# Three PSUM banks for turned weights and a new order of query tiles in a forgetting attention

### What is the reference?

```python
def one_block(args):                       # 128 query rows, all heads
    qblk, cqblk, pblk = args
    s = jnp.einsum('bqhd,bkhd->bhqk', qblk, k, preferred_element_type=jnp.float32) * scale
    s = s + jnp.transpose(cqblk, (0, 2, 1))[..., None] - ck_t
    mask = k_pos[None, :] <= pblk[:, None]
    s = jnp.where(mask, s, -jnp.inf)
    p = jax.nn.softmax(s, axis=-1)
    return jnp.einsum('bhqk,bkhd->bqhd', p.astype(v.dtype), v)
```

### What was edited?

The tiles of a group come in the order long, short, long, short. A short tile has at most 512 keys, so the odd score slot needs one bank in place of two, and the bank that comes free is a third one for turned weights: a turn waits for the PL of three steps before. Two sums are inverted by one reciprocal, after the second tile's exponential. NEEDED lists how many tiles of a group must be normalised ahead of each step, and the scores ahead lie in steps 0, 1, 3 and 4 in both kinds of group.

```diff
-TILE_QT = ((7, 6, 1, 0), (5, 4, 3, 2))
+TILE_QT = ((7, 1, 6, 0), (5, 3, 4, 2))
+NEEDED = ((1, 3, 3, 3, 3, 3, 3, 4), (1, 3, 3, 4, 4, 4))
-AHEAD = ((0, 1, 3, 5), (0, 1, 2, 4))
+AHEAD = ((0, 1, 3, 4), (0, 1, 3, 4))
+def turned_bank(st):
+    return 1536 + 512 * (st % 3)
...
# GpSimd, attention()
-                    pool.wait_ge(S["inv_done"], t + 1)
+                    pool.wait_ge(S["inv_done"], t // 2 + 1)
...
# TensorE, turn_weights(g, i)
-            o, due = 2048 + 512 * (st % 2), 4 - first_column(g, i) // P
-            if i == 0 or due > 4 - first_column(g, i - 1) // P:
+            o, due = turned_bank(st), NEEDED[g % 2][i]
+            if i == 0 or due > NEEDED[g % 2][i - 1]:
                 pe.wait_ge(S["p_normed"], 4 * g + due)
-            if st > 1:
-                pe.wait_ge(S["p_lo"], st - 1)
+            if st > 2:
+                pe.wait_ge(S["p_lo"], st - 2)
...
# ScalarE, weights_hi(g, i), and VectorE, weights_lo(g, i)
-            o = 2048 + 512 * (st % 2)
+            o = turned_bank(st)
...
# VectorE, inverse(g, a)
-            dve.wait_ge(S["exp_done"], t + 1)
-            dve.reciprocal(RIN[:, t % 8:t % 8 + 1], SUMS[:, t % 8:t % 8 + 1]).then_inc(S["inv_done"], 1)
+            if a % 2:
+                dve.wait_ge(S["exp_done"], t + 1)
+                dve.reciprocal(RIN[:, t % 8 - 1:t % 8 + 1], SUMS[:, t % 8 - 1:t % 8 + 1]).then_inc(S["inv_done"], 1)
```

### What did one profiled run look like?

One profiled execution on the slowest core, in us unless ns is written; L12 is line 12 of the kernel. 1 busy time (PEld: TensorE's weight loads), 2 busy tenths in 40 slices (PEclk: granted clock), 3 DMA queues, 4 the chain that ended last, 5 costly groups with the idle time before them and its releaser, 6 DMA issues.

```text
span 3665.9 us, 48884 instructions
## 1 busy us (share of the span) xinstructions
PE 3313.7 (90%) x18144; PEld 2961.8 (81%) x18144; DVE 1484.4 (40%) x2225; ACT 1004.5 (27%) x1612; POOL 1115.0 (30%) x571
## 2 busy tenths in 40 slices
PE   8999997969999999985997788788869999999985
PEld 2249795969999999985997666555669999999985
DVE  2322727254344444345003377711143443444444
ACT  1112626043112122123112377611034121121222
POOL 0013131623333333332332255400223333333331
PEclk9999999989999999998998899988889999999997
DMA  8651112211111111111543444355111111111111
GB/s 299 235 199 41 45 40 78 67 40 40 46 40 46 46 40 46 41 40 42 180 152 99 117 118 122 90 167 160 63 34 40 46 40 46 40 46 46 40 46 54
DMA packets 108641, 294.90 MB, mean 80 GB/s; under 512 B 14240, under 2 KB 48416, under 8 KB 101392
## 3 DMA queue, kind: packets, MB, share of 16 engines
q1 hardware_dynamic: 93936, 244.51, 21.5%
q10 hardware_dynamic: 14624, 49.34, 4.0%
HBM read 253.98 MB, written 39.83 MB: 80 GB/s over the span
## 4 chain that ended last, share of the span: by engine, by line
PE 65%; DVE 7%; SPq 4%; ACT 3%; issue 3%; DMA 2%; POOL 0%; DVEq 0%; ACTq 0%; POOLq 0%
PE PS L538 60%; SPq L426 3%; DVE TN L1233 1%; DVE HL L1242 1%; DVE PL L1595 1%; PE PS L719 1%; SPq L433 1%; DVE NEGM L1581 1%; DVE OT L1606 1%; PE PS L704 1%; PE PS L703 1%; ACT PX L1107 1%; ACT T L1116 1%; PE PS L731 1%; ACT PY L1107 0%
## 5 line engine op out<-in xcount | busy, mean ns | idle before, releaser
L474 POOL TENSOR_TENSOR WH<-WRAW,ZERO 128x1024 fp32r<-128x1024 f32 x214 | 407.5, 1904 | 2286.2 <-ACTq L865 1217.8
L538 PE MATMUL PS<-HH,WH 128*128 128x342 f32 (+1 forms) x3384 | 756.6, 332 | 102.9 <-DVE HL L1242 95.2
L538 PE MATMUL PS<-HL,WH 128*128 128x342 f32 (+1 forms) x3384 | 754.8, 331 | 0.0
L538 PE MATMUL PS<-HH,WL 128*128 128x342 f32 (+1 forms) x3384 | 750.8, 330 | 0.0
L538 PEld LDWEIGHTS PS<-HH,WH 128*128 128x128 f32 x3384 | 600.0, 190 | 117.5 <-issue 69.9
L538 PEld LDWEIGHTS PS<-HL,WH 128*128 128x128 f32 x3384 | 605.4, 190 | 0.2
L538 PEld LDWEIGHTS PS<-HH,WL 128*128 128x128 f32 x3384 | 603.8, 190 | 1.9
L477 POOL TENSOR_TENSOR WL<-WRAW,WH 128x1024 fp32r<-128x1024 f32 x214 | 545.1, 2547 | 16.8
L1459 DVE SCALAR_TENSOR_TENSOR FC<-FU,FCW,FC 128x1026 f32<-128x1026 f32 x96 | 242.4, 2525 | 593.2 <-ACT FC L969 593.2
L538 PE MATMUL PS<-AH,WH 128*128 128x342 f32 (+1 forms) x1152 | 257.9, 332 | 23.3 <-DVE AL L1477 23.3
L964 ACT ACTIVATE FU<-PS 128x1026 f32<-128x1026 f32 x96 | 98.9, 1030 | 583.1 <-PE PS L538 583.0
(11 more groups left out here) (268 smaller groups left out, 4025.8 us busy)
## 6 DMA issues: line engine op xcount, KB each, us to landing
WRAW<-in_wstream SPq DMA_DIRECT2D x214, 512.0 KB, 3.5
MWA<-in_mod_w SPq DMA_DIRECT2D x28, 1024.0 KB, 4.8
MWB<-in_mod_w SPq DMA_DIRECT2D x28, 1024.0 KB, 4.9
KB<-in_cache_k SPq DMA_DIRECT2D x32, 512.0 KB, 5.5
VB<-in_cache_v SPq DMA_DIRECT2D x32, 512.0 KB, 5.3
Q<-q_split SPq DMA_DIRECT2D x48, 256.0 KB
K<-k_split SPq DMA_DIRECT2D x48, 256.0 KB
out_kv<-STG ACTq DMA_DIRECT2D x16, 545.0 KB, 3.0
```

Source lines behind the costliest of these rows:

```text
L474: pool.tensor_tensor(WH[:, u, :], WRAW[:, u, :], ZERO[:].broadcast_to([P, UNIT]), ALU.add).then_inc(hi.sem, 1)
L538: mm = pe.matmul(PS[:, o:o + hi - lo], lhs(n), rhs[:, k, lo:hi], start=first and n == 0 and m == 0, stop=last and n == len(kts) - 1 and m ...
```

### How long did it take before?

| | |
|---|---|
| time, median of 3 | 3669.93 us (3667.1 to 3671.19) |
| profiled execution | 3667.35 us, span 3665.9 us |
| PE busy in the span | 3313.7 us (90%) |
| DVE busy | 1484.4 us (40%) |
| ACT busy | 1004.5 us (27%) |
| POOL busy | 1115.0 us (30%) |
| window 2100 to 2120 us (attention): PE, DVE, ACT, POOL busy | 16.49, 15.92, 14.03, 9.81 us of 20 |

### Did it help?

The kernel now needs 0.81% more time.

| | before | after |
|---|---|---|
| time, median | 3669.43 us (4 runs) | 3699.16 us (4 runs) |
| ratio to before, 95% interval | | 1.0081 (1.0064 to 1.0099) |
| span of the profiled execution | 3665.9 us | 3699.2 us |

The account below looks back on a forecast made before the run. In the prompt's attention, about 300 of 3669.93 us, no engine was taken as full; TensorE waits on splits. Gains of 27 and 5 us less a 6 us stall save about 26 us: 3644 us, between 3626 and 3661.

Parts of the forecast that it names:

- a stall of 0.4 us at that turn: Next group's second turn, needing tile 6 normalised after the pair's inverse: some 0.4 us stall, 6 us lost in 16 pairs.
- 5 us of gain: VectorE in the attention: 64 of 128 reciprocals of 162 ns go, 10 us, counted as 5 since VectorE isn't full.
- 27 us from the third bank: TensorE's turns start one step earlier; about 0.55 us gained at each of 50 waits for a split, 27 us.
- two long maxima would not stand together: Alternating long and short tiles keeps two long maxima and exponentials from standing together ahead of a split; no size given.
- The way to the other side: Weighings wait as long as turns did, tile 6's late normalisation stands in full: 27 us added, 3697 us; slower had chance 0.05.
- the late pass: GpSimd's normalisation of tile 6 after the pair's inverse; in the slower case its full 1.66 us counts in 16 pairs.

### Why was the prediction wrong?

**Main cause.** The change made the kernel 30 us slower because tile 6, now scored third in place of second and inverted together with tile 0, is normalised too late for the second turn of its group. TensorE waited 22.5 us for it in all, 1.48 us in a pair of groups, and its matmuls were busy 18.4 us longer (270.20 against 251.81 us for the same 1536), mostly since the clock fell to half behind these waits: 72.0 us of the attention ran at half clock, 31.7 before. With a reciprocal for each tile the time fell from 3699.16 to 3676.67 us; with GpSimd's pass over that tile cut from 896 to 128 columns, which leaves the rest unnormalised, to 3673.59; with both to 3664.47 us, below the 3670.47 of the kernel before measured with them.

**The step that failed first: a stall of 0.4 us at that turn, 6 us in 16 pairs.** The place was named and the pass was sized right (1.66 us forecast, 1.68 measured), but the stall was laid out without a working, and the wait was 1.48 us. What was missed is what starts the pass. Tile 6's sum was ready at 2140.11 us; the reciprocal for two tiles came 1.13 us later, behind tile 0's exponential and a PL on VectorE. With a reciprocal for each tile this wait measured 0.40 us, so the pairing is what the 0.4 left out. The saved reciprocals were counted as 5 us of gain. Giving them back cost VectorE 8.2 us (218.27 to 226.50) and made the kernel 22 us faster: 16.4 us of waits for tile 6 went, 2.8 us at the very first turn, where the pair had held tile 7 for tile 1, and 10.3 us of matmul time, while weighings waited 5.7 us longer for PL.

**27 us from the third bank.** The mechanism came in part. Turns wait no longer for PL (47.2 us before), and weighings do for only 12.4 us. But the bank was taken from the scores, and the prediction saw only that two long maxima would not stand together. It did not count that every long tile then has the same slot, so that its scores wait for the exponential of the long tile before: scores waited 25.7 us in 30 waits, 3.7 us before. In the new order a third bank against two was worth 22 us (3721.11 to 3699.16 us). Against the kernel before, with the late normalisation taken out, idle time fell only from 52.6 to 44.5 us, matmuls were busy 2.6 us longer, and the time fell by 6 us. The Trainium skill, Perfetto Trace Analysis, Optimization Strategy, says that the same gap repeated on an engine can mean too little PSUM for the next tile. This case's traces agree in part: a third bank took 23 us of such gaps away (35.5 to 12.4 us for PL), and 21 us of them came back at the slot that had given the bank (4.3 to 25.7 us).

**The clock was not in the sum.** Longer matmuls made up 18.4 of the 29.9 us in the attention, 14 to 18 of them by the clock (an estimate from the matmuls' 35.2 us more at half clock, and a start 0.57 in place of 0.34 us after the last). Each run that shortened the waits for tile 6 gave back busy time too: 10.3 us with a reciprocal for each tile, 15.8 us with the short pass as well.

**The way to the other side.** The prediction gave a way to 3697 us, in which weighings wait as long as turns had and the late pass stands in full. 3699.16 came, but the nearness is luck. The late pass is near (27 us told, 22.5 measured); weighings waited 12.4 us and not 47.2, and the clock and the shared slot filled the rest.

**What stays open.** With a reciprocal for each tile and the short pass TensorE still stood still 44 us of 299. With two of the scores ahead moved by a step as well, the place of the waits changed, not their sum (44.5 to 44.1 us). VectorE was busy 227 and ScalarE 208 of those 299 us, so neither is full; which order of their work would free TensorE wasn't tried. The change also put the third scores ahead in odd groups, tile 6's, in step 3, where the list before had step 2; no run tells what the earlier step would save.

### What carries over to other kernels?

When a change reorders work to free a buffer, follow for each consumer the whole chain to its input under the new order, with the place in each engine's queue, not only the wait that the buffer ends. Batching two small operations makes the first result wait for the second input: here pairing and order spared VectorE 8.6 us, and the kernel with a reciprocal for each tile was 22 us faster. And look at the releaser sums before and after: a wait that is replaced by one of the same size at the buffer that paid for it is no gain.

### What did the runs show of the hardware?

In the steady part of the attention TensorE's clock fell to half behind waits none of which was over 1.5 us. In the change it went to 0.50 in all 7 pairs of groups where two waits measured 1.24 to 1.27 and about 1.48 us, with 1.6 us of matmuls between them, and in one of the 8 where the first was 1.14 to 1.19. The sizes of the two waits alone don't decide it: the kernel before had waits of 1.25 to 1.27 and 1.40 us, with 1.8 us between, in 7 pairs, and the clock fell in 3 of them. What decides isn't shown. Idle time came with more than itself: 11.5 us more of it, and 18.4 us of longer matmuls.
